# Value pages issued by SyncE instead of Pool in a decoder step's paged attention

**Profile.** One profiled execution on the slowest core, in us unless ns is written; L12 is line 12 of the kernel. 1 busy time (PEld: TensorE's weight loads), 2 busy tenths in 40 slices (PEclk: granted clock), 3 DMA queues, 4 the chain that ended last, 5 costly groups with the idle time before them and its releaser, 6 DMA issues.

```text
span 2925.6 us, 33479 instructions
## 1 busy us (share of the span) xinstructions
PE 2255.7 (77%) x8984; PEld 1123.1 (38%) x8984; DVE 1374.0 (47%) x3291; ACT 646.0 (22%) x1448; POOL 1310.4 (45%) x1394
## 2 busy tenths in 40 slices
PE   7898888889899999895576575675766757657586
PEld 3456666634544444452232232232322323223242
DVE  3251111121320012135766767667667676675766
ACT  2255544411211001111111121111111211111131
POOL 0003333310300000014777777777777777777673
PEclk9898888889799999897787888888878878888798
DMA  4319999821412113116999999999999999999995
GB/s 151 131 40 345 377 347 350 305 87 58 151 36 86 58 38 140 48 58 239 349 385 368 368 380 364 376 378 361 379 367 367 370 365 381 373 364 376 397 367 179
DMA packets 255964, 779.57 MB, mean 266 GB/s; under 512 B 29633, under 2 KB 39010, under 8 KB 255778
## 3 DMA queue, kind: packets, MB, share of 16 engines
q0 software_dynamic: 177152, 637.62, 58.1%
q1 hardware_dynamic: 78754, 141.19, 13.7%
HBM read 769.53 MB, written 9.18 MB: 266 GB/s over the span
## 4 chain that ended last, share of the span: by engine, by line
PE 30%; DMA 7%; DVE 6%; issue 6%; POOL 3%; ACT 2%; DVEq 0%; POOLq 0%; ACTq 0%
PE ps L1781 28%; DMA arena<-in_peer_u_dram,arena 7%; POOL arena L1840 3%; DVE arena L1901 2%; PE ps L375 1%; DVE arena L1883 1%; ACT arena L1970 1%; DVE arena L1874 0%; ACT arena L2007 0%; DVE arena L1531 0%; ACT arena L1964 0%; DVE arena L1536 0%; DVE arena L1869 0%; DVE arena L1875 0%; DVE arena L1867 0%
## 5 line engine op out<-in xcount | busy, mean ns | idle before, releaser
L1781 PE MATMUL ps<-arena 128*128 128x512 f32 x2048 | 963.0, 633 | 489.3 <-ACT arena L1970 488.9
L1901 DVE CUSTOM_DVE_ANT_0 arena<-arena 128x1024 f32<-128x1024 f32 x544 | 660.6, 1225 | 360.3 <-DMA arena<-in_peer_u_dram,arena 347.1
L1781 PEld LDWEIGHTS ps<-arena 128*128 128x128 f32 x2048 | 412.6, 204 | 1039.0 <-issue 1038.8
L1840 POOL DMA_INDIRECT arena<-in_peer_u_dram,arena x536 | 553.2, 1032 | 272.0 <-issue 148.8
L1840 POOL DMA_INDIRECT arena<-in_peer_v_dram,arena x544 | 587.4, 1080 | 174.3 <-issue 164.1
L375 PE MATMUL ps<-arena 128*128 128x512 f32 x1320 | 580.1, 599 | 9.2 <-ACT arena L2007 6.5
L375 PEld LDWEIGHTS ps<-arena 128*128 128x128 f32 x1320 | 249.4, 191 | 330.4 <-issue 325.8
L515 POOL DMA_DIRECT2D arena<-in_cache_v_dram x256 | 137.5, 538 | 463.2 <-issue 343.6
L1970 ACT ACTIVATE arena<-arena 128x128 f32<-128x128 f32 x512 | 192.5, 397 | 459.1 <-PE ps L1781 429.9
L1666 POOL DMA_INDIRECT arena<-in_peer_u_dram,arena x8 | 7.7, 962 | 496.1 <-DVE arena L1567 485.2
L852 ACT ACTIVATE arena<-ps 128x512 f32<-128x512 f32 x256 | 136.0, 601 | 108.8 <-PE ps L732 108.4
(11 more groups left out here) (241 smaller groups left out, 1702.3 us busy)
## 6 DMA issues: line engine op xcount, KB each, us to landing
arena<-in_cache_k_dram SPq DMA_DIRECT2D x256, 256.0 KB, 5.5
arena<-in_cache_v_dram POOLq DMA_DIRECT2D x256, 256.0 KB, 5.4
arena<-in_w_in_dram SPq DMA_DIRECT2D x13, 2048.0 KB, 8.1
arena<-in_peer_u_dram,arena POOLq DMA_INDIRECT x544, 6.3
arena<-in_peer_v_dram,arena POOLq DMA_INDIRECT x544, 6.3
arena<-in_peer_w_q_dram SPq DMA_DIRECT2D x4, 2048.0 KB, 8.1
arena<-in_state_ret_dram SPq DMA_DIRECT2D x8, 512.0 KB, 4.8
out_ret_sample_dram<-arena SPq DMA_DIRECT2D x8, 512.0 KB, 3.1
```

Of the source, the lines that this page charges most:

```text
L1781: last = pe.matmul(ps[:, V_SUM + n, :], DIAG[:, k % DIAGS, :], ring[k][:, n * 512:(n + 1) * 512], start=(k == 0), stop=(k == RING - 1))
L1840: pool.indirect_dma_start(ring[k], None, table, bass.IndirectOffsetOnAxis(ap=IDX[:, p, k:k + 1], axis=0)).then_inc(row_in[k], 16)
L1901: dve.tensor_tensor_reduce(ring[k], ring[k], HCUR[:, p, :], 1.0, 0.0, ALU.mult, ALU.add, A16[:, p, k:k + 1]).then_inc(u_used, 1)
```

**Timings so far.**

| | before |
|---|---|
| time, median of 3 runs | 2920.86 us (2916.64 to 2934.5) |
| profiled execution: time / span | 2927.25 / 2925.6 us |
| granted TensorE clock, mean | 0.87 |
| PE / DVE / ACT / POOL busy | 2255.7 / 1374.0 / 646.0 / 1310.4 us |
| `DMA` row, slices 4 to 7 (219 to 512 us) | 345, 377, 347, 350 GB/s |
| DMA queues, by packets' time | software_dynamic 58.1%, hardware_dynamic 13.7% of 16 engines |

**Computes.**

```python
k_past = cache_k[i][page_table].reshape(DB, past_len, SB_HEADS, SB_HEAD_DIM)
v_past = cache_v[i][page_table].reshape(DB, past_len, SB_HEADS, SB_HEAD_DIM)
...
z = einsum('bqhd,bkhd->bhqk', q, k) * (q.shape[-1] ** -0.5) + bias
log_not = where(mask, log_sigmoid(-z), 0.0)
suffix = cumsum(log_not, axis=3, reverse=True) - log_not
a = where(mask, exp(log_sigmoid(z) + suffix), 0.0)
return einsum('bhqk,bkhd->bqhd', a, v)
```

**Patch.** The value pages are issued by SyncE, in one stream with the key pages, a half of values between two halves of keys. Pool has no instructions in this block. The waits on buffers are the same; the wait for the earlier stores, Pool's before, now stands ahead of SyncE's loop.

```diff
+                def load_values(b, half):
+                    for r in range(4):
+                        ids = page_ids(sp, b, half, r)
+
+                        sp.wait_ge(values_used, b * 8 + (4 * (1 - half) + r + 1))
+                        load_pages(sp, "cache_v", ids, VP[:, r, :, :], values_in[r])
+
+                sp.wait_ge(stored, 16 * n_stored[0])
                 with sp.Fori(0, DECB - 1) as b:
                     load_keys(b, 0)
+                    load_values(b, 1)
                     load_keys(b + 1, 1)
+                    load_values(b, 0)
                 load_keys(DECB - 1, 0)
-
-
-            @block.gpsimd
-            def _(pool):
-                def load_values(b, half):
-                    for r in range(4):
-                        ids = page_ids(pool, b, half, r)
-
-                        pool.wait_ge(values_used, b * 8 + (4 * (1 - half) + r + 1))
-                        load_pages(pool, "cache_v", ids, VP[:, r, :, :], values_in[r])
-
-                pool.wait_ge(stored, 16 * n_stored[0])
-                with pool.Fori(0, DECB) as b:
-                    load_values(b, 1)
-                    load_values(b, 0)
+                load_values(DECB - 1, 1)
+                load_values(DECB - 1, 0)
```

**Effect.** Slower: a run takes 7.8% more time than it did.

The kernel became slower: 3152.54 us, median of 8 runs (3150.51 to 3160.48), against 2922.23 us (2916.64 to 2935.09) for the kernel before, a ratio of 1.0781 with a 95% interval of 1.076 to 1.0802. That is 230 us more.

A forecast was written before the change was run, and what follows sets the result against it. The prediction took SyncE's issuing to become the limit in place of the transfers: 223.1 + 123 x 4.84 + 1.5 = 820 us for the last issue, instead of 600.9, so an end about 218 us later, 3138 us, range 3118 to 3165.

The forecast's parts named there:

- SyncE's instruction time: In the paged-cache attention, SyncE's 32 page issues per half-sequence need 38.7 us, above the transfers' 24 us, so SyncE becomes the limit.
- The kernel before: In the paged-cache attention it was held by the transfers: DMA share 0.97 from 363 to 411 us, about 24 us per half-sequence.
- Its place on the path: After the last value page, issued near 820 us instead of 600.9, all is unchanged, so the kernel ends about 218 us later.
- The order in the one stream: Keys of half n+2, then values of half n+1, match TensorE's buffer returns: no wait before an already free buffer.
- The period of a group: Four table loads and four page issues on SyncE take 4.84 us, with no wait, over 123 periods after 223.1 us.
- two windows of the kernel before: SyncE's issues: 16.0 us without waits (three periods, three steps) minus 11.2 us when busy (two periods, three steps) give 4.8 us.
- one long issue: In the window from 132.7 to 150.4 us, one issue of 1.997 us was counted as 0.333, leaving 16.0 us.
- The way in which it would not have been slower: SyncE keeps two groups per 6 us, the transfers stay the limit, time 2921 us; chance of within 1%: 0.03.
- the 3.3 us between groups: The time between SyncE's groups of page issues; the not-slower case took it as partly semaphore waits.

**Why the prediction was right.**

**The main cause is SyncE's instruction time.** The prediction said that SyncE, with 32 page issues per half-sequence instead of 16, would become the limit, because for a group of four pages the four loads from the page table and the four issues take about 4.8 us, and the eight groups of a half-sequence 38.7 us, above the 24 us in which the transfers of a half-sequence pass. That is what happened. After the change SyncE waited for a buffer once, 4.7 us in a stage of 612 us, and the DMA engines were a third idle. With the loads from the table taken out, still one engine and one queue, the kernel took 2886.66 us instead of 3152.54: less work for SyncE gave back the whole 230 us. That run also read the pages in order; but with a quarter of the stage's bytes taken away and every instruction kept, the kernel took 3158.59 us, so less work for the transfers gains nothing.

**The kernel before** was said to be held by the transfers. That is shown only in part: its DMA share from 219 to 601 us was 0.94, but TensorE waited for pages only 31.6 us in the stage, and SyncE waited 50.5 us for buffers that TensorE still used. The forecast did not need it: the 24 us per half-sequence were measured, and SyncE's 38.7 us lie far above them.

**Its place on the path.** The prediction held that the delay of the last value page would show in full at the end, since what follows is unchanged. In the profiled executions the last value page went out 230.2 us later and the span grew by 233.6 us; the medians differ by 230.3 us. Nothing behind the stage gave any of it back.

**The order in the one stream.** It was expected to add no waiting. That one wait of 4.7 us, at the start of the stage, is all there was.

**The size.** 3138 us was predicted and 3152.54 measured, inside the range; two terms were off, in opposite directions. The period of a group, taken as 4.84 us from the difference of two windows, averaged 4.72 us outside the loop's turns, which is 15 us less over 123 periods. And the sum had no term for the loop: at each of its six turns SyncE stands still for 3.9 to 4.6 us behind the branch, 25.0 us in all. The kernel before lost 0.3 us at each turn, so its trace did not show it. With the loop written out the stretches vanished, and the kernel took 3084.66 us.

That the 4.84 us came so near was partly luck. The working set two windows of the kernel before against each other, and took one long issue out of the earlier one, 130 to 160 us, which has no waits. The trace shows that all four issues of its first group were long, and the twelve of the other three groups were not (SyncE's key issues from 132 to 140 us, then from 140 to 151 us: count, ns min/median/max, first and last start):

```profile
L515 SPq DMA_DIRECT2D arena<-in_cache_k_dram x4: 409/860/1997, 132.7 to 136.2; - x4
...
L515 SPq DMA_DIRECT2D arena<-in_cache_k_dram x12: 332/333/342, 140.3 to 150.4; - x12
```

From the second line a group of this code, written out without a loop, takes (10.1 - 3 x 0.52) / 2 = 4.3 us, 0.52 us being the step from issue to issue. By 4.3 us the same sum would have given 3074 us, below the range. The other window lies in the loop and by itself gives (11.2 - 3 x 0.52) / 2 = 4.8 us; the trace lists no wait of SyncE in it. So 4.8 us is right for the loop's code, but the comparison that was to show that it holds no wait does not show it; without the long issues it would have pointed to waits.

**The way in which it would not have been slower** was that the 3.3 us between groups hid waits for TensorE. They did not: the period was 4.7 us on average after the change too, with one single wait in the stage.

The Trainium skill, DMA: Bandwidth & Descriptors, section Issuing engines are not separate DMA queues, says that transfers from several engines run on the same 16 DMA engines and that issuing from several saves only the sequencer's time to start them, "which is usually small relative to the DMA itself". The runs agree with the first part: without the table loads SyncE's queue alone carried 387 GB/s at a DMA share of 1.06 of the 16 engines. They show the limit of the second: with four table loads, starting 1 MB took SyncE 4.7 us, longer than the 3 us in which 1 MB passes in the kernel before (24 us for 8 MB).

**What to carry to other kernels.**

Count what the issuing engine executes per transfer, loads of page numbers and address arithmetic included, and set that sum against the time in which the bytes pass. Here the profile's busy rows show nothing of SyncE; the limit was read from the starts of its issues and from its missing waits. The second issuing engine was worth what it took off the first one's instruction stream. Before moving its work over, make each issue cheap enough: here the changed kernel gained 266 us without the loads from the table, its shorter loop included, and 68 us with the loop written out and constant addresses. And when timing a step from a window, look at each period in it, not only at its ends.

**What was not expected of the hardware.**

- The branch back in the longer loop. The loop's body doubled, from 8 groups to 16, and the step behind the branch grew from 0.3 us at each turn to between 3.9 and 4.6 us. The instruction queue moved 61 packets in the changed kernel, 24 in the kernel before and 43 with the loop written out. The packets' times in the trace say more. At the first turn the branch is at 298.8 us, two packets of 8 KB start at 299.7 and 301.0 us, and the next instruction is at 302.7 us; at each of the other five turns two packets start in the stretch too. In the kernel before, this queue moves no packet between 265.2 and 554.9 us, in which five of its six turns fall. Without the table loads, with the loop kept, the queue moved 21 packets, none between 267.3 and 610.6 us, and the stretch was 0.3 us at each turn. So instructions are fetched again at each turn of the longer body; that SyncE waits for just these packets is read from the times. The Trainium skill, Runtime: NRT & Kernel Launch, section Instruction fetch mechanics, states that a taken branch to a target outside the instructions held forces a fetch by DMA before execution goes on; the trace agrees in place and in packets.
- One queue on SyncE with cheap issues held a higher rate than the two queues of the kernel before: 387 against 353 GB/s in the same stretch, and 41 us of the kernel. It is not that two queues cannot carry it: the kernel before reached 386 GB/s from 267 to 315 us. Four things differ in that run, and which of them brought the gain stays open: one queue, pages read in order, no loads from the table, and TensorE's clock. The mean granted clock was 0.99 of full speed from 234 to 560 us, where the kernel before had 0.86 from 219 to 601 us, and TensorE was busy 264.1 us instead of 317.4 for the same work.
